# The second mixer's read-out is copied out of PSUM before the sample states are updated

**Trace summary.** The page is one execution under the profiler, slowest core; times in us unless marked ns, Lnnn a source line. Parts: engine busy times, 40 slices in busy tenths (PEclk is TensorE's granted clock), DMA queues, the critical chain, the costliest instruction groups (busy, mean ns, idle before and its releaser), DMA issues.

```text
span 2116.2 us, 33522 instructions
## 1 busy us (share of the span) xinstructions
PE 2029.2 (96%) x13365; PEld 1852.4 (88%) x13365; DVE 1054.2 (50%) x1234; ACT 430.1 (20%) x675; POOL 894.7 (42%) x568
## 2 busy tenths in 40 slices
PE   6999999799999999999999999999899999999996
PEld 5989989699999999989998745546599999999996
DVE  4655546554414414576982256566633441452345
ACT  3232323321100100131212323323211110010011
POOL 4323333145454544564554114223454545454543
PEclk9999999999999999999999999999999999999998
DMA  4122212122222222224222374865822222222222
GB/s 175 53 71 86 83 53 86 43 75 74 79 70 80 70 79 75 82 89 151 79 97 89 132 257 170 279 219 191 312 75 80 70 77 72 80 69 80 70 80 90
DMA packets 82079, 224.48 MB, mean 106 GB/s; under 512 B 6352, under 2 KB 11344, under 8 KB 81232
## 3 DMA queue, kind: packets, MB, share of 16 engines
q1 hardware_dynamic: 73344, 202.94, 28.7%
q10 hardware_dynamic: 8656, 20.39, 2.6%
HBM read 170.06 MB, written 53.25 MB: 106 GB/s over the span
## 4 chain that ended last, share of the span: by engine, by line
PE 86%; DVE 7%; DMA 2%; ACT 2%; issue 1%; POOL 1%; DVEq 0%; SPq 0%; ACTq 0%; POOLq 0%
PE psd L211 12%; PE psd L212 12%; PE psd L216 12%; PE psd L217 11%; PE psd L215 11%; PE psd L218 11%; PE psm L1408 2%; PE psm L429 2%; PE psd L1301 1%; PE psd L1290 1%; PE psd L1227 1%; DMA c_s<-CsB 1%; DVE ntmp L306 1%; PE psd L1279 1%; DVE xl L324 1%
## 5 line engine op out<-in xcount | busy, mean ns | idle before, releaser
L2000 POOL CAST whi<-wraw 128x1024 fp32r<-128x1024 f32 x223 | 236.7, 1062 | 933.8 <-PE psd L218 498.9
L2002 POOL TENSOR_TENSOR wlo<-wraw,whi 128x1024 fp32r<-128x1024 f32 x223 | 542.7, 2434 | 17.9
L211 PE MATMUL psd<-xh,whi 128*128 128x320 f32 x896 | 285.4, 319 | 10.1 <-ACT xh L269 4.1
L211 PE MATMUL psd<-ah,whi 128*128 128x320 f32 x864 | 269.6, 312 | 13.1 <-DVE ffs L978 7.7
L215 PE MATMUL psd<-xl,whi 128*128 128x320 f32 x896 | 278.9, 311 | 2.9 <-POOL xl L324 2.3
L216 PE MATMUL psd<-xl,whi 128*128 128x320 f32 x896 | 278.0, 310 | 0.0
L217 PE MATMUL psd<-xh,wlo 128*128 128x320 f32 x896 | 278.0, 310 | 0.0
L212 PE MATMUL psd<-xh,whi 128*128 128x320 f32 x896 | 278.0, 310 | 0.0
L218 PE MATMUL psd<-xh,wlo 128*128 128x320 f32 x896 | 277.9, 310 | 0.0
L212 PE MATMUL psd<-ah,whi 128*128 128x320 f32 x864 | 268.2, 310 | 0.0
L216 PE MATMUL psd<-al,whi 128*128 128x320 f32 x864 | 268.0, 310 | 0.0
(11 more groups left out here) (403 smaller groups left out, 3191.7 us busy)
## 6 DMA issues: line engine op xcount, KB each, us to landing
wraw<-w SPq DMA_DIRECT2D x224, 512.0 KB, 3.4
CsA<-st_c SPq DMA_DIRECT2D x7, 1024.0 KB, 6.5
CsB<-st_c SPq DMA_DIRECT2D x7, 1024.0 KB, 9.0
c_s<-CsA SPq DMA_DIRECT2D x7, 1024.0 KB, 5.2
c_s<-CsB SPq DMA_DIRECT2D x7, 1024.0 KB, 7.9
ztp<-st_c SPq DMA_DIRECT2D x5, 1024.0 KB, 7.9
CsC<-st_c SPq DMA_DIRECT2D x5, 1024.0 KB, 8.1
c_s<-ztp SPq DMA_DIRECT2D x5, 1024.0 KB, 4.3
```

The source lines that it names most:

```text
L211: pe.matmul(o0, wh, x0, start=st, stop=False)
L2000: pool.tensor_copy(whi[s][:], wraw[s][:]).then_inc(w_high, 1)
L2002: pool.tensor_tensor(wlo[s][:], wraw[s][:], whi[s][:].bitcast(F32), ALU.subtract).then_inc(w_split, 1)
```

**Old kernel.**

| what | value |
|---|---|
| median of 3 runs | 2119.97 us |
| the profiled execution, its span | 2117.95 us, 2116.2 us |
| PE busy | 2029.2 us, 96% |
| DVE busy | 1054.2 us, 50% |
| granted TensorE clock, mean | 0.987 |
| share of PE in the chain of waits | 86% |
| PE's L429 waited for the last copy (DVE L692) | 4.0 us in 3 times |
| state update L689, two instructions, in the second head's stretch | 1.40 us |
| ACT's first exponential L741 there, its start and length | 146.58 us, 0.74 us |
| ACT's square L757 there, its start and length | 148.69 us, 0.74 us |
| ten matmuls of level 0 (L429) there | 1.38 us |
| state update L689 and ACT's square L757, last head, start | 403.54 us, 405.77 us |

**Reference program.**

```python
f = lb + (1.0 - lb) * jax.nn.sigmoid(af)                      # A: gates, then their running sum b
b = jnp.cumsum(fb, axis=2)                                    # fb = log f
...
def step(S, inp):                                             # B: _retention_chunked
    qb, kb, vb = inp
    att = jnp.einsum('bhjd,bhsd->bhjs', qb, kb) * D[None]
    o = jnp.einsum('bhjs,bhsv->bhjv', att, vb) + w_in[None, :, :, None] * jnp.einsum('bhjd,bhdv->bhjv', qb, S)
    S_new = g_L[None, :, None, None] * S + jnp.einsum('bhsd,bhsv->bhdv', kb * w_tail[None, :, :, None], vb)
    return S_new, o
...
oB = _rmsnorm(oB, p['ret_norm'][a]) * jax.nn.silu(hd(bg, B_HEADS))
```

**Change tried.** The two copies move out of `b_vec_tail` into `b_vec_out`, which runs right behind the running sum of the gates of the next head. The state update stays where it was. TensorE's norm of group B now waits for the update of banks 2 and 3 by name, and the list of steps that the semaphores count gets the new order. Behind the last head the copies come directly ahead of the update.

```diff
         bV = Steps(sem("bV"), ["tq", "sq", "q", "tk", "sk", "k", "d0", "d1", "qh0", "qh1",
-                   "S0", "S1", "S2", "S3", "vm", "Sa0", "Sa1", "u0", "u1", "mixn", "mixg"])
+                   "S0", "S1", "S2", "S3", "vm", "u0", "u1", "Sa0", "Sa1", "mixn", "mixg"])
...
         def b_pe_norm(pe, h):
+            pe.wait_ge(bV.sem, bV.at("Sa1", h))
             pe_headnorm(pe, h, bP, bS, gb["k"])
...
-        def a_vec_gates(v, h):
+        def a_vec_gates(v, h, beside=None):
...
             v.tensor_tensor_scan(ga["b"][:], reset, ga["f"][:], 0.0, ALU.mult, ALU.add).then_inc(aV.sem, 1)
+            if beside is not None:
+                beside()
             v.wait_ge(aS.sem, aS.at("eb", h))
             v.tensor_tensor(ga["q"][:], zq[:], ga["eb"][:], ALU.mult).then_inc(aV.sem, 1)
...
+        def b_vec_out(v, h):
+            v.wait_ge(bP.sem, bP.at("oS", h))
+            v.tensor_copy(gb["t"][:, 0:SEQ], bank[0]).then_inc(bV.sem, 1)
+            v.tensor_copy(gb["t"][:, SEQ:T], bank[1][:, 0:P]).then_inc(bV.sem, 1)
+
         def b_vec_tail(v, h):
-            v.wait_ge(bP.sem, bP.at("oS", h))
             for r in range(2):
...
-            v.tensor_copy(gb["t"][:, 0:SEQ], bank[0]).then_inc(bV.sem, 1)
-            v.tensor_copy(gb["t"][:, SEQ:T], bank[1][:, 0:P]).then_inc(bV.sem, 1)
...
-                a_vec_gates(v, h)
+                a_vec_gates(v, h, (lambda: b_vec_out(v, h - 1)) if prev else None)
...
             vec_mask_v(v, H - 1, gb, bV, bS)
+            b_vec_out(v, H - 1)
             b_vec_tail(v, H - 1)
```

**Effect.** The edit hardly moved the run time (-0.33%).

| | before | after |
|---|---|---|
| median of 13 runs, run side by side | 2120.96 us | 2113.30 us |
| ratio after to before, 95% interval | | 0.9967 (0.9959 to 0.9975) |
| profiled execution, its span | 2117.95 us, 2116.2 us | 2116.55 us, 2114.7 us |
| running sum to running sum, heads 1 to 2, heads 2 to 3 | 89.20, 89.01 us | 87.45, 87.44 us |

A forecast was written before the change was run, and what follows sets the result against it. TensorE was taken to bound the kernel where the change acts. 4.5 us from three heads plus 0.5 us behind the last gave 5.0 us, so 2115.0 us, range 2112.8 to 2117.8.

The forecast's parts named there:

- the wait was on the path: TensorE before level 0: idle 1.34 us until the read-out's second copy is done, three times, 4.0 us in all; goes.
- faster by over 0.2%: Whole kernel: a gain of over 0.2% (4.2 us), chance 0.65; within 0.2% had 0.32, slower 0.03.
- the copies hide in VectorE's idle 0.81 us: VectorE behind the running sum: the two copies, 0.88 us together, use its 0.81 us idle for ScalarE's exponential.
- A slip of 0.1 us: Chain of the gates behind the moved copies: it slips by only 0.1 us.
- neither the update nor the square would hold the norm: Norm behind level 0: update ends near 148.0, square near 148.2, while level 0 keeps TensorE until 148.5.
- 1.49 us a head: Level 0, counted from start to start: 147.30 instead of 148.79, 4.5 us for three heads.
- For the last head it said 0.5 us: Norm behind the last head: TensorE's 0.43 us idle goes, with the pace again 0.5 us.

**Why the prediction was nearly right, and where it was short.**

The main cause of the measured outcome: TensorE no longer stands idle in front of level 0 of heads 1 to 3, since the second read-out copy is done 4.8 us before TensorE needs its banks, and not 1.4 us after. It paid 1.6 us in each head (89.04 us from one head's running sum to the next before, 87.45 us after; in head 3 the lead over the kernel before grew from 4.46 us at the read-out to 6.06 us at the norm), 4.8 us in all, and with that wait alone put back (the copies done a second time behind the update, and level 0 waiting for those), all else as changed, the gain was gone (2121.20 us, ratio 1.0004, 0.9995 to 1.0013).

- That the wait was on the path, and would go wholly, was right. It was 4.0 us in 3 times before and isn't in the list after. The forecast of faster by over 0.2% came true with 0.33% (0.25 to 0.41%). With the loop alone changed the kernel took 2113.67 us against 2120.56 us; with the last head alone changed 2119.83 us, no difference that can be measured.
- That the copies hide in VectorE's idle 0.81 us behind the scan was right. A slip of 0.1 us was forecast for the chain behind; the next multiplication starts 2.87 us after the scan in both kernels. The Trainium skill, Perfetto Trace Analysis, section Tensor Engine Instruction (MATMUL, LD_WEIGHTS), says that ScalarE and VectorE take their instructions strictly in turn. By that rule the place in the program decides; the traces agree, as the second copy ended 8.2 us behind the read-out's last matmuls before (148.66 against 140.42) and ends 2.0 us behind them now (141.32 against 139.28), with nothing but its place changed.
- That neither the update nor the square would hold the norm was right: they end at 146.72 and 146.80 and the norm starts at 147.26. Without the place behind the scan that margin is gone: with the copies put right ahead of the update, where both had stood before, a head took 87.94 us, 0.5 us more than with the full change.
- The sum was a little short, in two terms. The forecast took 1.49 us a head from start to start of level 0; the heads measured 1.59. For the last head it said 0.5 us, though the same way of counting gives 0.43 + 0.15, nearly 0.6; the timeline measured 0.7. The missing 0.1 us in both is a slower start behind a wait, which the forecast left out: the ten matmuls of level 0 take 1.38 us after a wait and 1.27 us without one, and the start of the norm behind them comes 1.21 or 1.11 us later; behind the last head the norm's two pairs of matmuls start 0.65 us apart after the wait and 0.53 us without it. The Trainium skill, TensorE: Matmul & The Clock Gate, section Step-by-step: what each phase is for, says that a matmul's drain overlaps the fill of the next, which a lone one can't have. That fits these rows, where matmuls noted with 0.31 us follow each other every 0.15 us, but no run here takes the 0.1 us apart. The terms as measured give 4.8 + 0.7 = 5.5 us, where 5.0 was forecast.
- The measured 7.0 us (5.3 to 8.7) is larger than the forecast's 5.0 us, though the time itself, 2113.3 us, lies in the range given (2112.8 to 2117.8), near its fast end. Against the 5.5 us that the timelines carry, it leaves 1.5 us that the two traces can't assign, and the interval reaches down to 5.3 us. So the mechanism was foreseen, and the last 1.5 us was not: nothing in the forecast stands for it.

Why do the two profiled executions differ by only 1.5 us? The granted clock in two stretches behind the loop, TensorE alone (window, its length, busy time, PEclk, DMA share, GB/s), first after, then before:

```profile
370.00:380.00 10.00, 8.99 (x31) 0.50 0.00 0
410.00:420.00 10.00, 7.83 (x34) 0.58 0.31 95
```

```profile
370.00:380.00 10.00, 7.40 (x34) 0.83 0.18 52
410.00:420.00 10.00, 4.77 (x23) 0.83 0.20 65
```

In the execution after, TensorE ran the whole stretch from 370 to 380 us at the lower level, 0.50 or 1.2 GHz, and was near it again at 410. Ahead of the first stretch it had waited 2.3 us for the masked values, as it had before the change. The same instructions can be followed: right behind level 0 of head 3 the kernel after was 6.06 us ahead (1.14 us of it from a stretch ahead of the change), at the end of group A behind the last head only 4.50, and between the second and the third residual sum of the output projection it lost another 2.46 us. There the lead was 3.05 us; the rest went further on, 0.5 us near 950 us and 0.9 us between 1500 and 1535 us. This execution was a costly one for its kernel, 2116.55 us where the median is 2113.30, and the one before a cheap one, 2117.95 us against 2120.96. With only the loop changed, the same two windows had 0.83 and 0.83. So these low stretches come and go between executions, and they are of the change's own size: these two took 3.7 us of the lead here (6.06 and the last head's 0.7, less 3.05). The full change gained 7.0 us where its timelines carry 5.5, the loop alone 7.8 (5.3 to 10.4) where they carry 4.8, and the copies merely put ahead of the update 4.5 (2.3 to 6.6) where they carry 4.0. Of the two kernels that keep the wait, the one with only the last head changed gained 0.2 us and the one with the wait put back -0.8 us, where 0.7 was to come. That leans one way, but only the loop's surplus passes its interval.

Does the change make the low stretches rarer? The mean granted clock of whole executions gives no sign of it: it was 0.9862 over the 13 executions with the change and 0.9863 over 26 before it. It was 0.9880 over the six executions with only the loop changed. Over 75 executions of the six kernels, each compared with the others of its own kernel, 0.001 more of this clock went with 1.0 us less time. By this estimate the loop's six executions owe 1.7 us of their 7.8 to their clock, and the 6.1 us left agree with 4.8 within the noise of 2.6 us. The full change's 1.5 us isn't explained by it and stays open, within its interval.

**What to carry to other kernels.**

Where one engine waits for a step of another, look at what stands ahead of that step in the same engine's order and whether the waiter needs it: here 1.4 us of updates stood ahead of 0.88 us of copies that TensorE was waiting for. Give each moved step its deadline from the waiter's timeline, and place it in an idle gap ahead of it; the reorder alone brought 1.1 us a head, the gap the last 0.5. Count a removed wait from start to start of the waiting engine's instructions and not by the idle time noted, 1.34 us here where 1.59 came back, and judge a change of a few microseconds by the period of its loop, whose two values in a trace agreed within 0.06 us in five of the six traces, and not by two spans.

**What the runs showed of the hardware that was not expected.**

- A wait costs more than the idle time that the profile notes for it. Noted were 1.34 us, gained 1.59: 0.15 us since the last matmul's noted end lies that far behind the point at which the next could have started, and 0.1 us of slower start behind the wait.
- The granted clock behind the loop, where waits of 1.0 to 2.4 us stand between TensorE's pieces of work in every kernel, was 0.50 over ten microseconds (370 to 380) in one execution and 0.83 or 0.84 in the five others. Over the 70 us from 360 to 430, in which all six have nearly the same work, it was 0.83 in that one and 0.90 to 0.93 in the others. Single executions lay between 2110.24 and 2116.55 us with the change, and between 2111.77 and 2122.31 us before it.
- The shift moved other work too. VectorE's first product for the level behind level 0 of head 1 (L582) starts at 148.27 and takes 2.07 us after the change, while GpSimd's subtraction for the weights runs from 147.59 to 149.99; before the change the same one (L579) started at 151.01, as GpSimd's ended at 151.09, and took 0.48 us. TensorE wasn't held by it: its next level started 5.71 us behind level 0, and 5.81 us before the change. No run here takes the cause apart.
